# Expert weights loaded further ahead, and a router on both token blocks at once

### Which function is being tuned?

```python
def hier_moe(h, w_grp, b_grp, w_exp, b_exp, w_gate, w_up, w_down):
    ...
    p_grp = jax.nn.softmax((hf @ w_grp).astype(jnp.float32) + b_grp, axis=-1)
    g_sel = jnp.argmax(p_grp, axis=-1)
    p_g = jnp.take_along_axis(p_grp, g_sel[:, None], axis=-1)
    e_logits = ((hf @ w_exp).astype(jnp.float32) + b_exp).reshape(T, N_GROUPS, EXP_PER_GROUP)
    e_logits = jnp.take_along_axis(e_logits, g_sel[:, None, None], axis=1)[:, 0]
    top_p, top_i = lax.top_k(jax.nn.softmax(e_logits, axis=-1), TOP_K)
    gates = (p_g * top_p / jnp.sum(top_p, -1, keepdims=True)).astype(h.dtype)
    ...
    # each expert: (silu(x @ w_gate) * (x @ w_up)) @ w_down, weighted by its gate
```

### What does the change do?

Four more units of the first two pairs get places in buffers that are idle then: three (`ONCE`, units 7, 11 and 20) in `B7`, `B1` and halves of `B4` and `B5`, used once a layer, and the twelfth ring buffer is waited for by its own last user. The order of the first loads and what they wait for are new. `Xhi` and `Xlo` keep X's order (the gather reads them with a stride of eight elements), one block of `Xhi` is made by ScalarE and one by VectorE, both ahead of the transposed copies. The router's operations take both token blocks at once, ranks count from 1, the eight comparisons of `m_hot` are one, and the gates come after it. The first `turn` stands behind the first gate matmuls. `Yacc` is no longer cleared; the first block is copied.

```diff
+ONCE = (7, 11, 20)
...
+EXPERT_UNITS = 12 * PAIRS - len(ONCE)
...
+        once = [B[7][:].rearrange("p a b -> p (a b)"), B[1][:].rearrange("p a b -> p (a b)"),
+                nc.alloc_sbuf_tensor_at("B4_B5", [P, UNIT], F32, offset=place["B4"] + 4 * D)[:]]
...
-                                if not first:
-                                    sp.wait_ge(w_free, pos - MORE)
-                                elif slot < R:
-                                    sp.wait_ge(w_free, pos)
-                                elif slot == R:
-                                    sp.wait_ge(pj_pe, PROJ_DONE[PROJ_AT[("wo_r", "wo_f")[l]] + 1] + TB)
-                                sp.dma_start(panel(slot), w[i, e, half]).then_inc(w_landed[slot], 16)
...
+                def open_ring(t):
+
+                    pos = place_of[t][2]
+                    sp.wait_ge(w_free, pos if t < MORE_AT else pos - MORE)
+                    open_slot(t)
...
+                for t in (0, 1):
+                    open_ring(t)
+                if l == 0:
+                    sp.wait_ge(tr_src, TRANS_AT["y_r"] + 1)
+                    for t in range(MORE_AT, MORE_AT + MORE):
+                        open_slot(t)
+                    open_once(0)
+                    open_once(2)
+                else:
+                    sp.wait_ge(at_o, H // 4 * 3)
+                    for x in (0, 1, 2, 4):
+                        open_slot(MORE_AT + x)
+                    open_once(2)
+                for t in (2, 3, 4, MORE_AT + MORE):
+                    open_ring(t)
+                if l:
+                    sp.wait_ge(pj_pe, PROJ_DONE[PROJ_AT["wo_f"] + 1] + TB)
+                    for x in (3, 5):
+                        open_slot(MORE_AT + x)
+                    open_once(0)
+                sp.wait_ge(tr_src, TRANS_AT[f"moe{l}"] + 1)
+                open_once(1)
+                for n in opening[R + MORE:]:
+                    load_next(1, n - 12)
...
-                        mm(a, Xhi[:, t, w], m_hot[:, t, :], t == 0, False)
-                        mm(a, Xlo[:, t, w], m_hot[:, t, :], False, t == TB - 1,
+                        hi, lo_ = [v[:, t, :].rearrange("p (q k) -> p k q", k=KC)[:, k, :] for v in (Xhi, Xlo)]
+                        mm(a, hi, m_hot[:, t, :], t == 0, False)
+                        mm(a, lo_, m_hot[:, t, :], False, t == TB - 1,
...
+                    if x == 0 and first:
+                        pe.wait_ge(rt_dve, 4 * opening)
+                        for c in range(2):
+                            turn(c, bank[2 + c])
...
-                stay_busy(7, 5)
-                pe.wait_ge(rt_dve, 3 * l + 3)
+                stay_busy(7, 4)
+                pe.wait_ge(rt_dve, 4 * l + 3)
...
-                for j in range(2):
-                    turn(j, bank[2 + j])
-                quad(n, first=True)
...
+            def hot(e0):
+
+                return dve.tensor_tensor(m_hot.rearrange("p t (e s) -> p t e s", s=CAP),
+                                         cst("slots").unsqueeze(1).unsqueeze(1).to_broadcast([P, TB, 4, CAP]),
+                                         rt_rank[:, :, bass.ds(e0, 4)].unsqueeze(3).to_broadcast([P, TB, 4, CAP]),
+                                         ALU.is_equal)
...
+                link(dve.tensor_tensor(rt_ohg, wide(cst("eight")), rt_if[:, :, 0:1].to_broadcast([P, TB, 8]), ALU.is_equal))
+                link(dve.tensor_tensor(rt_own, own, groups, ALU.mult))
+                link(dve.tensor_reduce(rt_es, rt_own.rearrange("p t g e -> p t e g"), AX.X, ALU.add))
...
+                link(dve.tensor_tensor(rt_rank, ranks, rt_sel, ALU.mult))
+                hot(0).then_inc(mo_sel, 1)
...
             def moe(l):
+                dve.tensor_copy(Xhi[:, 0, :], X[:, 0, :]).then_inc(mo_hi, 1)
                 transposes(f"moe{l}", xt)
-                dve.wait_ge(mo_hi, l + 1)
+                dve.wait_ge(mo_hi, 2 * l + 2)
                 for t in range(TB):
-                    dve.tensor_tensor(strided(Xlo[:, t, :], KC), natural(X[:, t, :], KC), strided(f32(Xhi[:, t, :]), KC),
-                                      ALU.subtract)
+                    dve.tensor_tensor(Xlo[:, t, :], X[:, t, :], f32(Xhi[:, t, :]), ALU.subtract)
```

More of the change, by code:

```diff
@@ L85, in shape_constants @@
         "aug_one": (aug < 16)[:, None],
-        "slots": np.broadcast_to(np.arange(CAP)[None, :], (P, CAP)),
+        "slots": np.broadcast_to(np.arange(1, CAP + 1)[None, :], (P, CAP)),
         "minus_half": np.full((P, 1), -0.5),
@@ L127, in take, with begin_experts @@
         return self._at(self.pos % R, dmas)
+    def begin_experts(self):
+        self.turn = 0
     def take_expert(self):
@@ L138, in skip_second_trunk @@
             self.take(dmas)
-        for _ in range(12 * PAIRS):
+        for _ in range(EXPERT_UNITS):
             self.take_expert()
@@ L202 @@
 PAIRS = N_EXP // 2
-MOE_AT = [SPLIT_AT["kv_f"] + 20, SPLIT_AT["kv_f"] + 20 + 12 * PAIRS + 20]
+EXPERT_UNITS = 12 * PAIRS - len(ONCE)
+MOE_AT = [SPLIT_AT["kv_f"] + 20, SPLIT_AT["kv_f"] + 20 + EXPERT_UNITS + 20]
 PROJ_N = {n: k for n, k, _ in PROJ}
@@ L376, in build @@
         m_hot = Br[3][:, D + BANK:2 * D].rearrange("p (t s) -> p t s", t=TB)
-        ye_hi, ye_lo = Br[9][:, 0:D], Br[5][:, 0:D]
+        ye_hi, ye_lo = Br[9][:, 0:D], Br[5][:, D:2 * D]
         m_hotT = [Br[9][:, D + BANK * i:D + BANK * (i + 1)] for i in range(2)]
-        m_g4 = B[5][:, 1, 0:8].rearrange("p (t e) -> p t e", t=TB)
-        m_slot = [B[5][:, 1, 8 + 2 * i:10 + 2 * i] for i in range(2)]
         _r, _at = B[4][:, 0, :], [0]
@@ L389, in build @@
         rt_g8, rt_gm, rt_ohg, rt_ex = rt(16, TB), rt(16, TB), rt(16, TB), rt(8, TB)
-        rt_es, rt_em, rt_ge, rt_se, rt_t = rt(16, TB), rt(16, TB), rt(16, TB), rt(16, TB), rt(16, TB)
+        rt_es, rt_em, rt_ge, rt_se = rt(16, TB), rt(16, TB), rt(16, TB), rt(16, TB)
+        rt_own = rt(2 * N_EXP, TB).rearrange("p t (g e) -> p t g e", g=N_GRP)
+        rt_top = rt(TB * 16, TB).rearrange("p t (k e) -> p t k e", k=2)
         rt_if, rt_sum, rt_nm, rt_e2, rt_w1 = rt(16, TB), rt(4), rt(4), rt(4), rt(4)
@@ L393, in build @@
         rt_cnt = rt(2)
+        m_g4, m_slot = rt(8, TB), [rt(2) for _ in range(2)]
         ov_flag = [sb(f"ov_flag{l}", [P, 1], I32) for l in range(LAYERS)]
@@ L416, in build @@
         w_landed = [sem(f"w_landed{i}") for i in range(R + MORE)]
+        once_landed = [sem(f"once_landed{i}") for i in range(len(ONCE))]
         w_free = sem("w_free")
         in_landed = sem("in_landed")
-        c_landed = sem("c_landed")
         root_ready = sem("root_ready")
@@ L474, in build @@
         rk_in = sem("rk_in")
-        gn_chain = sem("gn_chain")
+        pool_chain = sem("pool_chain")
         gn_var = sem("gn_var")
@@ L504, in build @@
         mo_hi = sem("mo_hi")
-        mo_zero = sem("mo_zero")
         mo_s = sem("mo_s")
@@ L527, in build @@
         col_landed = sem("col_landed")
-        col_chain = sem("col_chain")
         col_set = sem("col_set")
@@ L646, in ffn @@
                 if cur.pos == 2:
-                    sp.dma_start(cs, A["c"]).then_inc(c_landed, 16)
+                    sp.dma_start(cs, A["c"]).then_inc(const_landed, 16)
                     sp.dma_start(const[:, P:], A["const"][:, P:]).then_inc(const_landed, 16)
@@ L702, in moe, with source, load_next @@
-                load_pair(0, True)
-                with cur.loop(sp, PAIRS - 1, R + MORE, R + MORE) as i:
-                    load_pair(i + 1, False)
+                def source(i, n):
+                    return (g, u, d)[n // 4][i, n % 2, n % 4 // 2]
+                def load_next(i, n):
+                    slot, _, pos = cur.take_expert()
+                    sp.wait_ge(w_free, pos - MORE)
+                    sp.dma_start(panel(slot), source(i, n)).then_inc(w_landed[slot], 16)
+                opening = [n for n in range(24) if n not in ONCE]
@@ new lines, in moe, with open_slot @@
+                cur.begin_experts()
+                place_of = [cur.take_expert() for _ in range(R + MORE)]
+                def open_slot(t):
+                    slot, _, _ = place_of[t]
+                    i, n = divmod(opening[t], 12)
+                    sp.dma_start(panel(slot), source(i, n)).then_inc(w_landed[slot], 16)
+                def open_ring(t):
+                    pos = place_of[t][2]
+                    sp.wait_ge(w_free, pos if t < MORE_AT else pos - MORE)
+                    open_slot(t)
@@ new lines, in open_once @@
+                def open_once(x):
+                    i, n = divmod(ONCE[x], 12)
+                    sp.dma_start(once[x], source(i, n)).then_inc(once_landed[x], 16)
+                for t in (0, 1):
[11 more added lines that the diff above has]
+                    open_once(2)
@@ new lines, in moe @@
+                for t in (2, 3, 4, MORE_AT + MORE):
[9 more added lines that the diff above has]
+                    load_next(1, n - 12)
+                with cur.loop(sp, PAIRS - 2, R + MORE, R + MORE) as i:
```

(137 more changed lines are left out.)

### What did one profiled run look like?

One profiled execution on the slowest core, in us unless ns is written; L12 is line 12 of the kernel. 1 busy time (PEld: TensorE's weight loads), 2 busy tenths in 40 slices (PEclk: granted clock), 3 DMA queues, 4 the chain that ended last, 5 costly groups with the idle time before them and its releaser, 6 DMA issues. The chain is left out here.

```text
span 2623.0 us, 40434 instructions
## 1 busy us (share of the span) xinstructions
PE 2420.7 (92%) x16092; PEld 1662.7 (63%) x16092; DVE 1290.9 (49%) x2019; ACT 738.7 (28%) x1086; POOL 157.0 (6%) x250
## 2 busy tenths in 40 slices
PE   8999899999998999999999999988798899998896
PEld 7997789978996799745965333433276753343332
DVE  7864578747865585645555222222366552222223
ACT  4334443344335533212212111111134421111111
POOL 1100001000110000012310000000000000000000
PEclk9999899999998999999998999999999899999998
DMA  8865148756862375443005999999943169999996
GB/s 341 311 240 195 62 176 311 259 200 225 313 248 89 144 289 180 133 167 104 4 24 211 423 423 423 424 424 424 401 145 129 36 238 423 422 424 424 423 424 279
DMA packets 109219, 690.75 MB, mean 263 GB/s; under 512 B 14780, under 2 KB 16124, under 8 KB 34216
## 3 DMA queue, kind: packets, MB, share of 16 engines
q1 hardware_dynamic: 88720, 618.10, 59.7%
q0 software_dynamic: 20320, 70.85, 7.3%
q10 hardware_dynamic: 56, 0.06, 0.0%
HBM read 687.85 MB, written 1.11 MB: 263 GB/s over the span
## 5 line engine op out<-in xcount | busy, mean ns | idle before, releaser
L740 PE MATMUL bank<-ring,B 128*64 128x512 f32 (+1 forms) x1728 | 549.0, 597 | 59.4 <-DMA ring<-in_moe_wgate 59.4
L740 PE MATMUL bank<-B_r 128*128 128x512 f32 (+1 forms) x1992 | 535.0, 354 | 13.0 <-DVE B_r L2402 6.0
L2056 DVE TENSOR_TENSOR ring_r<-ring,B_r 128x2048 fp32r<-128x2048 f32 x181 | 410.6, 2288 | 252.3 <-ACT B_r L1602 252.2
L1602 ACT ACTIVATE B_r<-ring 128x2048 fp32r<-128x2048 f32 x184 | 347.1, 1909 | 274.0 <-PE bank L740 271.7
L740 PEld LDWEIGHTS bank<-B_r 128*128 128x128 f32 x1992 | 345.4, 193 | 112.8 <-issue 50.6
L740 PE MATMUL bank<-xt_r,B_r 128*128 128x256 f32 x1408 | 395.1, 281 | 4.4 <-DVE ring_r L2056 2.4
L740 PE MATMUL bank<-xt_r,ring_r 128*128 128x256 f32 x1408 | 394.6, 281 | 0.0
L740 PEld LDWEIGHTS bank<-ring,B 128*64 128x64 f32 (+1 forms) x1728 | 184.2, 143 | 325.0 <-issue 315.4
L740 PE MATMUL bank<-B 64*64 64x64 f32 (+7 forms) x2528 | 253.0, 295 | 37.1 <-DMA rows<-in_moe_wup 19.6
L740 PEld LDWEIGHTS bank<-xt_r,B_r 128*128 128x128 f32 x1408 | 266.4, 189 | 8.1 <-issue 6.6
L740 PEld LDWEIGHTS bank<-xt_r,ring_r 128*128 128x128 f32 x1408 | 266.4, 189 | 0.0
(11 more groups left out here) (363 smaller groups left out, 2791.9 us busy)
## 6 DMA issues: line engine op xcount, KB each, us to landing
ring<-in_moe_wgate SPq DMA_DIRECT2D x128, 1024.0 KB, 23.3
rows<-in_moe_wup SPq DMA_DIRECT2D x64, 1024.0 KB, 24.7
wks<-in_moe_wdown SPq DMA_DIRECT2D x64, 1024.0 KB, 22.9
ring<-in_ffn_w_gate SPq DMA_DIRECT2D x44, 1024.0 KB, 4.9
ring<-in_ffn_w_up SPq DMA_DIRECT2D x44, 1024.0 KB, 7.4
ring<-in_ffn_w_down SPq DMA_DIRECT2D x44, 1024.0 KB, 7.7
wks<-in_ada_w POOLq DMA_DIRECT2D x72, 512.0 KB, 6.2
ring<-in_moe_wup SPq DMA_DIRECT2D x32, 1024.0 KB, 22.8
```

The costliest lines, as they stand in the source:

```text
L740: ins = pe.matmul(out, lhsT, rhs, start=start, stop=stop, skip_group_check=True)
L1602: act.activation(hi, ring[:, slot, :], ACT.Copy).then_inc(sp_hi, 1)
L2056: dve.tensor_tensor(ring_r[:, slot, :], ring[:, slot, :], f32(hi), ALU.subtract).then_inc(sp_lo, 1)
```

### How fast was the old version?

| | |
|---|---|
| median of 3 runs | 2613.24 us (2611.9 to 2632.0) |
| profiled execution, its own time | 2624.67 us |
| its span | 2623.0 us, mean granted clock 0.969 |
| PE busy | 2420.7 us (92%) |
| DVE busy | 1290.9 us (49%) |
| ACT busy | 738.7 us (28%) |
| HBM read | 687.85 MB, 263 GB/s over the span |

### What was expected?

Transfers at 423 GB/s were taken to pace both expert stages; resuming 15 us earlier with 10 us less to carry gave 25 us a layer, cut to 20 for TensorE's limit, 40 in all: 2573 us, range 2560 to 2590.

### Faster or slower?

New time over old: 0.9864, so faster.

The change took 2580.99 us (median of 4, 2578.61 to 2590.43) against 2619.45 us before, timed with it: ratio 0.9864, 95% interval 0.9837 to 0.9890. The medians lie 38.5 us apart; the ratio makes it 36 us (29 to 43). Forecast were 40.

A forecast was written before the change was run, and what follows sets the result against it.

The forecast's parts named there:

- Fifteen units instead of eleven, 10 us less to stream: Ahead of the first expert matmul: four more 1 MB units already there, at 2.5 us each, 10 us less to stream.
- One freed unit instead of six, some 2 us after the experts begin: At the experts' start: the next load waits for one freed unit, coming some 2 us after they begin instead of 10.6.
- Experts 7 us sooner: Ahead of layer 0's experts: earlier split, shorter router and moved turn let them begin near 1414 us instead of 1420.71.
- VectorE and the router: Ahead of the gather: low-part split beside the router's matmuls, 3 us; fewer, wider operations with gates last, another 3 us.
- Transfers resume 15 us earlier, 25 us a layer: At the experts' start: transfers resume near 1416 us, 15 us earlier, with 10 us less to carry: 25 us a layer.
- TensorE soon is the limit itself, so 20 us a layer in place of 25: In the expert stages: TensorE, 90% busy, soon becomes the limit, so 20 us a layer are gained, 40 in all.
- The way to no gain: a stride of eight elements in the gathers: In every pair's gathers: strided weight loads at twice 0.20 us cost 3 us a pair, some 45 a layer, time near 2660.
- The argument against it: Against the stride's cost in the gathers: X's strided transposes take only 0.13 us each.
- the main term, the transfers' start and lead: At each expert stage's start: transfers resume 15 us earlier with 10 us less to carry, 25 us a layer.

### Why was the prediction right, and which terms were off?

- **The cause.** The time fell by 36 us because the transfers of expert weights, which set the pace of both expert stages, resume earlier and with more already there. A stage is counted from X normalised to the first addition of its last block; the change took 32.5 us off the two. With the old loads and the new router they gained only 9.5 us and the kernel took 2611.0 us; with the new loads and the old router, unit-stride gather included, they gained 32.8 us and it took 2587.2. With the new order and waits but twelve units ahead, without the three extra ones, they gained 23.8. So 14.3 us come from the earlier restart and the twelfth unit, another 8.8 from the three units, and the new router with its strided gather adds nothing to the loads. With the gather back at unit stride the router does add: stages of 477 us, where the old router has 483.8 and 482.5.
- **Fifteen units instead of eleven, 10 us less to stream.** Right as a count, but not worth all of it. Without the three units that use a buffer once, a stage was 4.4 us longer, where their transfers take 7.4 (three of 1 MB at 424 GB/s): such a unit frees no buffer when it is used up, and with the strided gather on TensorE the transfers then waited for buffers (372 to 411 GB/s instead of 423 for some 70 us, about 3.7 us of transfer time). This dip needs both: it was gone without the three units, and gone with them when the gather read at unit stride.
- **One freed unit instead of six, some 2 us after the experts begin.** The mechanism was right and the size off: the load follows 5.3 us after in layer 0 and 3.6 us in layer 1. In layer 0 the granted clock was 0.66 in the 5 us in which the experts began, in layer 1 it was 1.00; at 1.00 it was 3.65 us too in layer 0, both at unit stride and with the old router.
- **Experts 7 us sooner.** They were 5.8 us sooner in layer 0 and 5.5 in layer 1. VectorE and the router gave what was counted: the gather begins 7 us sooner in layer 0 and 8 in layer 1. The gather itself gave some back, 7.96 us for 32 matmuls where before it took 6.74 at a granted clock of 0.55, and at unit stride and the change's clock of 1.00 it takes 4.09.
- **Transfers resume 15 us earlier, 25 us a layer.** Measured 11 and 12.4 us earlier, with 9.9 us less to carry, 21 and 22.3 us in place of 25; of these 17.3 and 15.2 came back in the stages. The dip takes about 3.5 us of the difference in each. In layer 1 another 3 us lie in a longer tail behind the last transfer, 12 us against 9, in which the granted clock fell to 0.50 for 2 us; in a second profile of the change it stayed at 1.00 there and the tail was about 10.
- **TensorE soon is the limit itself, so 20 us a layer in place of 25.** This step was not worked out from a row, and it was half right. Until 1770 us TensorE is idle for about 1% of the stage; but a pair takes it 28.2 us where its transfers need 29.7, it works off the lead, and the last pairs wait for units again. The transfers ran at 423 GB/s but for the dip, and they still set the end of the stage. At unit stride TensorE had room and the stages shrank by 21.6 to 23.5 us a layer, to 477.
- **The way to no gain: a stride of eight elements in the gathers.** The mechanism came true and the price did not. A weight load went from 0.19 to 0.34 us and a pair's gathers from 2.18 to 4.12 us; the prediction's price was 3 us a pair, 45 us a layer. But most of the 1.9 us a pair lay within TensorE's slack under the transfers. What was paid is 6 us a stage, 12 in all, shown by the gather put back to unit stride (477 against 483 us, twice). It lies in the dip, in layer 0 in a restart 4.3 us later, and in layer 1 in part in the longer tail; these parts were not taken apart further. In the total it measured 7 us in runs side by side, whose intervals overlap.
- **The argument against it was wrong.** The transposes of X read the same stride at 0.127 us each, and were taken as a sign that a strided load is free. Their loads last 0.193 us, where other transposes in this kernel, whose operand is packed, show 0.140: the row had to be compared with its like.
- The Trainium skill, "SBUF — State Buffer", section "Door 1: The DMA port swizzle", says that SBUF is read in lines of 16 bytes, that an access that goes to a new line pays, and that float32 can be strided by up to four elements for free. This trace agrees for a stride of eight: 0.19 to 0.34 us a load; strides of four and less were not run.

So the main term, the transfers' start and lead, was right and 3 to 4 us a layer too large, and the forecast of 40 us came near partly by luck: the 5 us a layer taken off for a limit by TensorE stand in no row, and happen to lie between the 3.7 and the 7.1 us that were lost to the dip and the tail.

### What carries over to other kernels?

In a stage that transfers pace, count first when the transfers resume and how much is already there; experts that begin 6 us sooner added nothing here, since the same change cost as much in strided reads. When an operand is laid out for its writer, look at how often it is read: the split happens once a layer, the gather in every pair. A buffer that is used once fills the start, but gives no buffer back to the transfers behind it: three such units, 7.4 us of transfers, were worth 4.4 us a stage with the strided gather.

### What did the runs show of the hardware?

- A weight load of 128x128 in fp32r took 0.19 us packed and 0.34 us at a stride of eight elements, and the matmuls of 256 columns came at the pace of the loads: 0.128 us a matmul packed, 0.249 strided, both at a granted clock of 1.00.
- TensorE's clock was fully granted (the 2.4 GHz level) during the strided gather, and was 0.66 in the 5 us behind it in layer 0, in which TensorE first stood idle for 1.14 us; so it was in three executions of four with that gather, and 1.00 in the fourth. Behind the packed gather, with the same idle time, and in layer 1 it stayed at 1.00. Behind the last transfer of layer 1 it fell to 0.50 (the 1.2 GHz level) for 2 us in one profile of the change and not in the other. What sets it off stays open.
- Splitting X in its own order was cheaper here: the low part took 2.35 us on VectorE for both blocks instead of 3.75 scattered, a high part 1.06 us on ScalarE instead of 1.87.
